# A gated mLSTM and S5 layer on eight cores: small products in column groups, the key bias summed by VectorE, a three-bank block table, h formed later

## The chip, the cores and the metric

One Trainium2 chip, all eight NeuronCores, one launch. Each core has TensorE (PE), VectorE (DVE), ScalarE (ACT), GpSimd (POOL) and SyncE (SP), which here issues nearly all DMAs. The metric is device microseconds of the slowest core.

## The reference

One layer of a decoder for a prompt of 512 tokens and 8 single-token samples, width 1024, followed by a final norm:

```
h = RMSNorm(x);  proj = h @ w_in + b_in  ->  q, k, v, o | i, f gate logits | u | gA, gB
A: mLSTM, 4 heads of 256:  C = decay C + w k v^T,  n = decay n + w k
   y = (w_inter q C + sum(w_intra (q.k) v)) / max(|w_inter q n + sum(w_intra q.k)|, exp(-m))
B: S5: 32 groups of 16 channels, 64 complex states each: s_t = a s_{t-1} + B u_t, y = Re(C s) + D u, GELU, GLU
x = x + (sig(gA) W_a(sig(o) norm(yA)) + sig(gB) W_b(yB)) W_out
x = x + (silu(hf w1) * (hf w3)) w2,  hf = RMSNorm(x);  y = RMSNorm(x)
```

The samples start from given states C, n, m and s; the prompt starts from zero. New states of both are outputs too. All is float32.

## The kernel before

Each core owns 64 prompt tokens and one sample (65 rows, `T`) for the outputs, and one eighth of the new matrix states. The prompt is rolled so that a core's own tokens are the last 64 of 512 slots; the 448 before them (`PAST`) are its past, masked where they aren't. Slots 512 to 519 are the samples, the core's own first.

**Weights** come as 140 units of 128x1024 float32 (512 KB), in the order u (2), q (8), u (2), absorbed k (8), o (8), gate B (8), v (8), gate A (8), head output (8), GLU (2), B output (4), out (8), then 66 units of the feed-forward part. SyncE's queue issues them in a ring of 6 buffers, later up to 25, each load after the last use of its buffer (`unit_used`). A unit is either *whole*, used in float32 by four matmul records of 512 columns, or *split*: ScalarE casts it to a high part (L580), VectorE subtracts to get the low part (L894), and TensorE adds three products of the parts (L1288), six records. The splits are written into the order of both engines by hand, as `ahead(n)`. No planner orders the work: each engine's stream is written out, and semaphores join them. ScalarE's and VectorE's streams are therefore queues: what stands behind a wait waits too.

**Start.** x arrives as features by slots (`h_features`); VectorE multiplies by the norm's gain (`x_gained`, L911), ScalarE squares. TensorE multiplies the gained x by the gate weights, 36 columns wide, once over 512 slots and once over 8 (L1328, L1329), then sums squares (L1336, L1337), then forms the S5 input u for all slots, four units (`project_u`, L1344, L1345). VectorE scales by the reciprocal root (`take_u`, L935 to L938).

**Middle.** q for the own rows (`dense`), its transposes; the small products of gate rows (`smalls`, L1373 to L1380); then q times the key bias, 8 products with a bias column spread over 128 stationary columns (L1389). Instead of forming k, the kernel absorbs the key weights into q: two units a head give `q_absorbed_tokens`, copied by VectorE and ScalarE (`take_gs`, L1051, L660), transposed by TensorE (`turn_g`, L1308) and copied again (`take_g`). Meanwhile VectorE forms powers times B (`cmul`), ScalarE spreads them (L653) and TensorE transposes them into the *block table* of the S5 scan, eight steps through two PSUM banks, copied in turn by ScalarE (L675) and VectorE (L1066). ScalarE also stacks u by its place in steps of four (`stack`, L617). The block table times the stacked u gives the *block states* of 16 pairs (L1440), again through two banks, copied by VectorE (L1078) and ScalarE (L687).

**Scan and scores.** With all block states copied, GpSimd runs the scan alone (`s5_scan`). TensorE forms scores from h of all slots (L1450; h is written over x at L1022 and L1024), the o gate, the weighted sums (L1473), gate B, then the numerators: eight value units (L1492), the sample's part from its old C with a q that is padded with zeros to 65 columns (L1499), and the value bias times the sum of weights (L1500). Then gate A, the keys (L1514), the samples' values (L1529, L1530), the matrix state (L1535) and the S5 outputs, which need the scan (L1540, L1544), in column groups:

```
mm(ps[r:r + 32, 3, T * c:T * c + T], CZ[:, part, q, :], XS[:, part, q, NB:NX], start=part == 0, stop=part == 1)
```

The rest is head output, GLU, B output, out and the feed-forward part.

## Time and profile before

| | us |
|---|---|
| median of 3 runs | 384.14 (382.65 to 399.03) |
| the profiled execution, its own time | 378.93 |
| its span on the slowest core (core 5) | 377.1 |
| spans of the eight cores | 367.3 to 377.1 |
| busy: TensorE, VectorE, ScalarE, GpSimd | 352.5, 239.7, 199.2, 133.5 |
| DMA, mean over the span | 229 GB/s |

All rows are of core 5. Times are counted from the first instruction of the core. The profiled execution's time stands some 5 us under the median of the other runs; sums of rows are to be set against 378.93, and differences may be carried to the median. A matmul record is one pass; a float32 product is two records. Records of matmuls overlap, so a rate is read from their starts and not from their durations.

### The profile page before, as it was taken

What the parts mean: (1) busy time and instruction counts of PE and PEld (TensorE: products, weight loads), DVE (VectorE), ACT (ScalarE), POOL (GpSimd) and SP (SyncE); (2) the same over time, 40 slices, a digit from 0 to 9 for tenths busy, and PEclk for the clock granted to TensorE, in tenths of its full rate; (3) what the DMA queues carried; (4) which work ended last, traced back from release to release, by engine and by line L of the source; (5) the groups of instructions that cost most, each with busy time, mean ns of one, the idle gap of its engine ahead of it and who ended that gap; (6) DMA issues with size and microseconds to landing.
All of it is one profiled execution on the core that took longest, in us unless ns stands there. A gap on an engine that the chain in (4) does not pass through costs nothing.

```text
span 377.1 us, 4506 instructions; the slowest of 8 cores (367.3 to 377.1 us)
## 1 busy us (share of the span) xinstructions
PE 352.5 (93%) x1649; PEld 222.4 (59%) x1649; DVE 239.7 (64%) x328; ACT 199.2 (53%) x284; POOL 133.5 (35%) x188
## 2 busy tenths in 40 slices
PE   7899999894999999989999999999999999999993
PEld 5287388553788558546445585664545554545571
DVE  2768598983426557340525753488668888797884
ACT  2746663877345055130436343517378767576774
POOL 2578420000019999899999910001000000000001
PEclk9899999698899999999999999998999999999998
DMA  7963872094209397299569319679999999999960
GB/s 180 325 202 105 272 255 84 3 274 169 56 23 280 96 311 269 95 294 299 204 209 334 129 32 309 278 210 246 342 322 335 317 336 321 345 311 332 350 260 28
DMA packets 23186, 86.19 MB, mean 229 GB/s; under 512 B 2688, under 2 KB 2944, under 8 KB 22524
## 3 DMA queue, kind: packets, MB, share of 16 engines
q1 hardware_dynamic: 22654, 84.46, 69.2%
q0 software_dynamic: 288, 1.22, 0.8%
q8 instruction: 13, 0.21, 0.3%
q10 hardware_dynamic: 222, 0.23, 0.2%
q14 instruction: 9, 0.07, 0.1%
HBM read 84.41 MB, written 1.48 MB: 228 GB/s over the span
## 4 chain that ended last, share of the span: by engine, by line
PE 64%; DMA 20%; DVE 9%; ACT 4%; issue 2%; SPq 0%; DVEq 0%; ACTq 0%
PE ps L1288 22%; DMA w<-wst 17%; PE ps L1286 8%; DVE w_low L894 4%; PE ps L1450 4%; PE ps L1492 4%; PE ps L1473 4%; PE ps L1440 3%; DMA h_features<-xt 2%; PE ps L1514 2%; ACT w_high L580 2%; PE ps L1535 2%; PE ps L1328 2%; PE ps L1345 2%; PE ps L1344 2%
## 5 line engine op out<-in xcount | busy, mean ns | idle before, releaser
L894 DVE TENSOR_TENSOR w_low<-w,w_high 128x1024 fp32r<-128x1024 f32 x105 | 137.7, 1327 | 72.2 <-ACT w_high L580 71.2
L580 ACT CAST w_high<-w 128x1024 fp32r<-128x1024 f32 x105 | 108.8, 1048 | 85.7 <-DMA w<-wst 68.5
L1288 PE MATMUL ps<-w_high,rows_high 128*65 128x512 f32 (+1 forms) x124 | 51.2, 413 | 1.3 <-DVE w_low L894 1.2
L1288 PE MATMUL ps<-w_high,rows_low 128*65 128x512 f32 (+1 forms) x124 | 47.0, 379 | 0.0
L1288 PE MATMUL ps<-w_low,rows_high 128*65 128x512 f32 (+1 forms) x124 | 46.9, 378 | 0.0
L459 POOL TENSOR_TENSOR tree_product<-s_states,abar_powers 128x896 f32<-128x896 f32 (+11 forms) x16 | 20.7, 1292 | 58.1 <-ACT s_states L687 56.9
L877 POOL TENSOR_TENSOR x_normed<-x,g_final 65x512 f32<-65x512 f32 x1 | 1.3, 1260 | 109.7 <-DVE x L1258 109.7
L1288 PEld LDWEIGHTS ps<-w_high,rows_high 128*65 128x65 f32 x124 | 16.9, 136 | 17.9 <-DVE w_low L894 5.6
L463 POOL TENSOR_TENSOR s_states<-s_states,tree_product 128x896 f32<-128x896 f32 (+11 forms) x16 | 25.4, 1587 | 1.3
L462 POOL TENSOR_TENSOR tree_product<-tree_product,tree_cross 128x896 f32<-128x896 f32 (+11 forms) x20 | 22.5, 1127 | 1.6
L1288 PE MATMUL ps<-w_high,h_own_high 128*65 128x512 f32 x42 | 20.1, 480 | 3.0 <-DVE w_low L894 3.0
L1288 PEld LDWEIGHTS ps<-w_low,rows_high 128*65 128x65 f32 x124 | 16.8, 135 | 10.3 <-issue 2.6
L1288 PEld LDWEIGHTS ps<-w_high,rows_low 128*65 128x65 f32 x124 | 16.8, 135 | 10.3
L617 ACT COPY u_by_step<-u_before 32x224 f32<-32x224 f32 x32 | 18.9, 592 | 5.4 <-DVE u_own L938 4.7
L1286 PE MATMUL ps<-w,h_features 128*65 128x512 f32 x44 | 20.5, 594 | 0.0
L1288 PE MATMUL ps<-w_high,hidden_high 128*65 128x512 f32 x44 | 17.8, 404 | 1.9 <-DVE w_low L894 1.3
L1345 PE MATMUL ps<-x_gained,w 128*128 128x256 f32 x64 | 19.1, 379 | 0.0
L1344 PE MATMUL ps<-x_gained,w 128*128 128x257 f32 x64 | 19.1, 380 | 0.0
L1288 PE MATMUL ps<-w_low,hidden_high 128*65 128x512 f32 x44 | 17.3, 393 | 0.0
L1288 PE MATMUL ps<-w_high,hidden_low 128*65 128x512 f32 x44 | 17.2, 392 | 0.0
L1288 PE MATMUL ps<-w_high,h_own_low 128*65 128x512 f32 x42 | 16.5, 394 | 0.0
L1288 PE MATMUL ps<-w_low,h_own_high 128*65 128x512 f32 x42 | 16.5, 392 | 0.0
(360 smaller groups left out, 611.1 us busy)
## 6 DMA issues: line engine op xcount, KB each, us to landing
w<-wst SPq DMA_DIRECT2D x140, 512.0 KB, 13.3
x_tokens<-xtok SPq DMA_DIRECT2D x1, 2048.0 KB, 10.4
h_features<-xt SPq DMA_DIRECT2D x3, 512.0 KB, 9.2
c_own_sample<-c_own SPq DMA_DIRECT2D x1, 1024.0 KB, 8.6
v_part_weights<-wv_part SPq DMA_DIRECT2D x1, 1024.0 KB, 10.7
c_part_samples<-c_part SPq DMA_DIRECT2D x1, 1024.0 KB, 9.6
out_cs<-c_part_samples POOLq DMA_DIRECT2D x1, 1024.0 KB, 10.1
q_absorbed_tokens<-bias_gates SPq DMA_DIRECT2D x2, 260.0 KB
```

The lines of the kernel that those rows point to most:

```text
L459: own.add(tt(prod, frm, a_re, ALU.mult))
L462: own.do(tt(prod, prod, cross, ALU.add))
L463: own.do(tt(to, to, prod, ALU.add))
L580: act.copy(WH[HIGH_IN[i]][:], W[SLOT[n]][:]).then_inc(hi_ready, 1)
L617: own.add(act.copy(by_pair[32 * j:32 * j + 32, q, cs, 0:NB], uP[32 * q:32 * q + 32, cs, j:PAST:STEP]))
L894: return tt(to, whole, high.bitcast(F32), ALU.subtract)
L1286: return mm(out, rows[2], w[:, cols], start=start, stop=stop)
L1288: last = mm(out, rows[r], w[part][:, cols], start=start and t == 0, stop=stop and t == 2)
L1344: mm(ps[:, 4 + c % 2, 0:U_HALF], w[:, P * k:P * k + P], XG[:, k, 0:U_HALF], start=k == 0, stop=k == KC - 1)
L1345: last = mm(ps[:, 6 + c % 2, 0:PAST + T - U_HALF], w[:, P * k:P * k + P], XG[:, k, U_HALF:PAST + T], start=k == 0, stop=k == KC - 1)
L1450: last = mm(out, hT[:, k, P * i:P * i + P], G[:, k, :, 0:OWN], start=k == 0, stop=k == KC - 1)
L1473: last = mm(ps[:, 4 + k // 2 % 2, 256 * (k % 2):256 * (k % 2) + 256], XT[:, i, P * k:P * k + P], E[:, i, :], start=i == 0, stop=i == SC - 1)
```

## The change

- The gate products run as two halves of 260 slots in two column groups of one bank (partitions 0 to 35 and 64 to 99). The sums of squares move into the first u unit, after its fourth step. TensorE no longer waits for the raw gates before the root columns. VectorE takes the gates before the first u.
- q times key bias: VectorE multiplies and adds in pairs (`qprod`, `qsum`), and TensorE sums over partitions with one product by ones, after the first head's two absorbed units. VectorE's last `cmul` comes after its copy of that product and after `take_gs(0)`; its first one moves ahead of the unit split in the gate rows.
- x arrives in a buffer of its own (`x_features`). The own rows of h get a tensor (`h_own`). h for all slots is formed in place over `x_gained`, one of eight pieces per even block state, and the norms after it.
- The block table goes through three banks. Eight copies that stack u go from ScalarE before the table to both engines inside the block states; block 8 waits for them.
- The sample's part of the numerators is one column of q by C, in four column groups inside the value units, copied by VectorE to a row beside the value bias, and added with it by one product a head with two rows. The padded q and its memset go. C_PART and the next buffers wait for `num_done` 2.
- The samples' values run as four quarters of 64 columns in four column groups.

```
-                mm(ps[0:36, 2, :], WG[:, k, :], XG[:, k, 0:SEQ], start=k == 0, stop=k == KC - 1)
-                last = mm(ps[0:36, 3, 0:NS], WG[:, k, :], XG[:, k, SEQ:SLOTS], start=k == 0, stop=k == KC - 1)
+                mm(ps[0:36, 2, 0:HALF], WG[:, k, :], XG[:, k, 0:HALF], start=k == 0, stop=k == KC - 1)
+                last = mm(ps[64:100, 2, 0:HALF], WG[:, k, :], XG[:, k, HALF:SLOTS], start=k == 0, stop=k == KC - 1)
...
-            pe.wait_ge(sq2_ready, 1)
...
+            def squares():
+                pe.wait_ge(sq2_ready, 1)
...
+                    if (c, k) == (0, 4):
+                        squares()
...
-            pe.wait_ge(gates_raw, 1)
...
-            for h in range(H):
-                for e in range(NE):
-                    i = NE * h + e
-                    last = mm(ps[:, 7, T * h:T * h + T], cv("b_k")[:, i:i + 1].broadcast_to([P, P]), qT[:, i, :], start=e == 0, stop=e == NE - 1)
-            last.then_inc(qbk_done, 1)
...
+                if h == 0:
+                    pe.wait_ge(q_ready, 3)
+                    mm(ps[:, 7, 0:H * T], ones[:], qsum[:].rearrange("p h t -> p (h t)"), start=True, stop=True).then_inc(qbk_done, 1)
...
-                if n >= 2:
-                    pe.wait_ge(t_act if n % 2 == 0 else t_dve, n // 2)
+                if n == 2:
+                    pe.wait_ge(smalls_ready, 1)
+                if n >= 3:
+                    pe.wait_ge(t_act if n % 2 == 1 else t_dve, (n - 3) // 2 + 1)
...
+                if q == 8:
+                    pe.wait_ge(stacked, 4)
...
-            pe.wait_ge(h_ready, 2)
+            pe.wait_ge(h_ready, KC)
...
+                if k == 2:
+                    pe.wait_ge(c_in, 16)
+                    for d in range(NE):
+                        for h in range(H):
+                            last = mm(ps[32 * h:32 * h + 1, 3, 0:DH], qw[:, h, d:d + 1], C_OWN[:, NE * h + d, :], start=d == 0, stop=d == NE - 1)
+                    last.then_inc(num_done, 1)
...
+            pe.wait_ge(s_ready, 1 + H)
             for h in range(H):
-                for d in range(NE):
-                    mm(head_out(h), QW[:, NE * h + d, :], C_OWN[:, NE * h + d, :], start=False, stop=False, skip_group_check=True)
-                last = mm(head_out(h), Wsum[0:1, h, :], BR[:, DH * h:DH * h + DH], start=False, stop=True, skip_group_check=True)
+                last = mm(head_out(h), Wst[0:2, h, :], BR[:, DH * h:DH * h + DH], start=False, stop=True, skip_group_check=True)
...
-                mm(ps[0:NS, 6, P:P + DH], hT[:, k, SEQ:SLOTS], WV[:, k, :], start=k == 0, stop=False)
+                for j in range(4):
+                    mm(ps[32 * j:32 * j + NS, 6, P:P + 64], hT[:, k, SEQ:SLOTS], WV[:, k, 64 * j:64 * j + 64], start=k == 0, stop=False)
```

VectorE's order after the change:

```
+            ahead(N_KT + 2)
+            take_u(3)
+            own.do(tt(qprod[:], qT[:], bc(cv("b_k"), 2, [P, KC, T]), ALU.mult))
+            pairs = qprod[:].rearrange("p (h e) t -> p h e t", e=NE)
+            tt(qsum[:], pairs[:, :, 0, :], pairs[:, :, 1, :], ALU.add).then_inc(q_ready, 1)
             ahead(N_KT + 4)
-            take_u(3)
+            dve.wait_ge(qbk_done, 1)
+            dve.tensor_copy(qbk[:], ps[:, 7, 0:H * T]).then_inc(qbk_ready, 1)
+            take_gs(0)
             cmul(BC[:, :, :, 0:2, :].rearrange("p q c j n -> p q c (j n)"),
                  BC[:, :, :, 2:4, :].rearrange("p q c j n -> p q c (j n)"),
                  pw[:, 1, 0, :], pw[:, 1, 1, :], pn[:, 1, :], 32, bc_ready)
-            tt(hT[:, :, 0:PAST], XG[:, :, 0:PAST], bc(rb[:, 0:PAST], 1, [P, KC, PAST]), ALU.mult).then_inc(h_ready, 1)
...
             for q in range(0, PAIRS, 2):
                 dve.wait_ge(xs_done, q + 1)
                 dve.tensor_copy(XS[:, :, q, :], bank((2, 7)[q % 2], NX, 2)).then_inc(xs_dve, 1)
+                if q == 6:
+                    stack_one(1, 3, 3).then_inc(stacked, 1)
+                elif q < 6:
+                    own.add(stack_one(1, 3, q // 2))
+                k = q // 2
+                tt(hT[:, k, :], XG[:, k, :], rb[:], ALU.mult).then_inc(h_ready, 1)
...
+            dve.wait_ge(num_done, 1)
+            for h in range(H):
+                dve.tensor_copy(BR[0:1, DH * h:DH * h + DH], ps[32 * h:32 * h + 1, 3, 0:DH]).then_inc(s_ready, 1)
```

ScalarE's, in the same place: `stack(1, 2)` and `stack(1, 3)` leave its order after the second absorbed head; four `stack_one` come after its copies of block states 1, 3, 5 and 7, and its wait for h before the table goes.

## Rows read from the trace of the kernel before

**Rows 1.** The page: TensorE's busy time, share of the span, instructions.

```profile
PE 352.5 (93%) x1649; PEld 222.4 (59%) x1649; DVE 239.7 (64%) x328; ACT 199.2 (53%) x284; POOL 133.5 (35%) x188
```

**Rows 2.** The chain of waits, near the end: start, length, what.

```profile
308.73 19.91 DMA w<-wst
```

**Rows 3.** Stages: length, busy of five engines, granted clock, DMA share, GB/s.

```profile
66.60:73.50 6.90, 6.43 (x21) 4.40 (x21) 6.87 (x7) 6.26 (x9) 0.00 (x0) 0.51 0.00 0
...
90.50:97.40 6.90, 5.61 (x25) 4.70 (x26) 2.75 (x5) 2.94 (x6) 0.00 (x0) 0.51 0.01 3
...
330.00:360.00 30.00, 28.36 (x139) 16.67 (x138) 25.47 (x23) 21.37 (x23) 0.00 (x0) 1.00 0.99 336
```

**Rows 4.** TensorE's timeline at the start: start, length, line, what, records.

```profile
18.59 0.44 PE L1336 MATMUL ps<-s_states,ones 128*128 128x72 f32 x2
...
19.67 0.60 PE L1344 MATMUL ps<-x_gained,w 128*128 128x257 f32 x2
20.10 0.60 PE L1345 MATMUL ps<-x_gained,w 128*128 128x256 f32 x2
```

**Rows 5.** VectorE's timeline, the last two pieces of gained x.

```profile
15.38 0.89 DVE L911 TENSOR_SCALAR x_gained<-h_features,column_params 128x520 f32<-128x520 f32 x2
```

**Rows 6.** SyncE's queue, the issue of the first weight unit.

```profile
3.54 0.43 SPq L512 DMA_DIRECT2D w<-wst  x1
```

**Rows 7.** DMA issues in 3.4 to 3.9: count, size, us to landing.

```profile
w<-wst SPq DMA_DIRECT2D x1, 512.0 KB, 12.4
```

**Rows 8.** TensorE's timeline, small products to block states.

```profile
64.60 1.13 PE L1380 MATMUL ps<-minus_max_and_m_own,row_params 4*128 4x128 f32 x8
67.06 3.68 PE L1389 MATMUL ps<-q,column_params 128*128 128x65 f32 x16 [1.33 <-DVE u_own L938]
70.54 3.33 PE L1286 MATMUL ps<-w,q 128*65 128x512 f32 x4
73.17 0.93 PE L1288 MATMUL ps<-w_high,rows_high 128*65 128x512 f32 x1
...
77.87 0.65 PE L1308 MATMUL ps<-column_params,q_absorbed_tokens 65*128 65x65 f32 x8
...
91.79 5.73 PE L1425 MATMUL ps<-column_params,bbar_powers 128*128 128x128 f32 x24 [5.14 <-ACT block_table L675]
...
98.84 11.85 PE L1440 MATMUL ps<-u_by_step,block_table 128*128 128x177 f32 x64 [0.82 <-DVE q_absorbed L1055]
```

**Rows 9.** ScalarE's timeline, 72 to 88 us.

```profile
72.00 3.83 ACT L653 COPY bbar_powers<-bbar_compact 64x2048 f32<-64x2048 f32 x2
...
76.81 0.58 ACT L660 COPY q_absorbed_tokens<-ps 65x512 f32<-65x512 f32 x1
...
83.14 4.87 ACT L617 COPY u_by_step<-u_before 32x224 f32<-32x224 f32 x8
```

**Rows 10.** VectorE's timeline, 66 to 100 us.

```profile
66.92 1.22 DVE L991 TENSOR_TENSOR bbar_tmp<-bbar_compact,abar_powers 128x1024 f32<-128x1024 f32 x1
...
70.53 3.88 DVE L1022 TENSOR_TENSOR h_features<-x_gained,rstd_all 128x3584 f32<-128x3584 f32 x1
...
99.71 0.53 DVE L1078 COPY s_states<-ps 128x354 f32<-128x354 f32 x1 [0.49 <-PE ps L1440]
```

**Rows 11.** TensorE's timeline, numerators to S5 outputs.

```profile
180.75 1.03 PE L1499 MATMUL ps<-c_own_sample,q_sample_padded 128*65 128x256 f32 x4
...
186.93 0.58 PE L1505 MATMUL ps<-ones,den 1*65 1x1 f32 x8
...
211.00 3.62 PE L1529 MATMUL ps<-v_part_weights,h_features 128*8 128x256 f32 x16
...
215.07 7.41 PE L1535 MATMUL ps<-k_weighted,x_tokens 128*128 128x128 f32 x64
222.41 1.19 PE L1544 MATMUL ps<-s_states,c_blocks 128*32 128x65 f32 x64
```

**Rows 12.** GpSimd's timeline, the scan's last instruction.

```profile
215.13 1.13 POOL L494 COPY s_final<-s_states 128x64 f32<-128x64 f32 x1
```

More of the change, by code:

```diff
@@ L687, in _ @@
                 act.copy(XS[:, :, q, :], bank((2, 7)[q % 2], NX, 2)).then_inc(xs_act, 1)
+                if q == 7:
+                    stack_one(1, 2, 3).then_inc(stacked, 1)
+                elif q < 7:
+                    own.add(stack_one(1, 2, q // 2))
             act.wait_ge(smalls_ready, 1)
@@ L928, in _ @@
             dve.wait_ge(high_ready, H_OWN_PARTS)
[L929 removed]
+            low(HL[:], hO[:], HH[:]).then_inc(low_ready, 1)
             dve.wait_ge(rb_ready, 1)
             def take_u(c):
+                if c:
+                    own.settle()
+                    dve.wait_ge(u_ready, c)
                 dve.wait_ge(unit_used, AT_U[c] + 1)
@@ L938, in take_u, with cmul @@
                 ts(uO[:, c, :], u_raw[:, PAST:], cv("b_u")[:, c:c + 1], None, ALU.add).then_inc(u_ready, 1)
+            def cmul(out, src, a_re, a_im, a_ni, n, done=None):
+                m = [x[:, :, :, 0:n] for x in bt]
+                b4, b3 = [P, PAIRS, 2, n], [P, PAIRS, n]
+                own.add(tt(m[0], src, a_re.unsqueeze(2).unsqueeze(3).broadcast_to(b4), ALU.mult))
+                own.add(tt(m[1][:, :, 0, :], src[:, :, 1, :], bc(a_ni, 2, b3), ALU.mult))
+                own.do(tt(m[1][:, :, 1, :], src[:, :, 0, :], bc(a_im, 2, b3), ALU.mult))
+                if done is None:
+                    own.do(tt(out, m[0], m[1], ALU.add))
+                else:
+                    tt(out, m[0], m[1], ALU.add).then_inc(done, 1)
```

170 lines of the change are left out of this document (80 added, 90 removed).

## The prediction

> **What bounds the kernel now.** I read the granted clock by stage first, then the chain of waits, then the timelines of TensorE, VectorE and ScalarE around each edit, then GpSimd. TensorE is busy 93% of the span and its timeline has few holes [rows 1]; so time taken out of TensorE's stream counts, unless another chain is right behind it. Three such chains matter. The first is the handing of the B table and the absorbed queries through VectorE and ScalarE between 66 and 98 us: TensorE stood 5.14 us before the block table [rows 8]. The second is GpSimd's scan, which starts when the last block state is copied out and ends at 216.3, while TensorE asks for it at 222.41, so it has 6.1 us in hand [rows 11, 12]. The third is the weight stream: in 330 to 360 us the DMA engines are at 0.99 and the chain of waits runs through weight loads for 19.91 us on end [rows 2, 3]. That part moves a fixed amount after a fixed release, so it shifts with what comes before; it doesn't absorb a shift.
>
> **The change, part by part, in us of the slowest core's trace.**
>
> *Gates.* Today the last gate product ends when the squares start, at 18.59 [rows 4]. Two records of 257 columns take 0.43, thus 0.84 ns a column [rows 4], and a gate step of 520 columns takes 0.87. In two column groups side by side it takes 0.44. The last gained x is ready at 15.38 + 0.89 = 16.27 [rows 5], so the gates end at 16.8. The first S5 weight unit was issued at 3.54 and landed 12.4 later, at 15.9 [rows 6, 7], so it doesn't hold the next product. The squares move inside that product, which costs them nothing and makes the reciprocal root 1.6 later; TensorE asks for it only after two S5 units. Gain 1.8, passed on through the query projection, whose one wait on a weight load starts from TensorE's own release and moves along.
>
> *Key bias.* The small products end at 64.60 + 1.13 = 65.73, and the first absorbed unit starts at 70.54: 1.33 of wait and 3.68 of products go [rows 8]. In their place stands one 260-column product of 0.43. By itself this would be 4.3 more, 6.1 with the gates.
>
> *What is late next.* I think this gain is lost at once. In the new order VectorE waits for that product and copies it before it takes the first absorbed rows (0.4 and 0.6) and only then forms the last half of the B powers (3.7, from 66.92 to 70.6 [rows 10]). ScalarE waits for these, spreads them (3.83), splits a weight unit (1.0) and takes its half of the absorbed rows (0.58) [rows 9]. TensorE can't transpose before that. Counted from the end of the small products, now at 63.9: whole unit 1.7, split unit 1.4 (18 passes of split units ran from 73.17 to 77.87, six at the full clock are 1.4), key bias 0.4 + 0.2 until seen, VectorE 4.7, ScalarE 5.5; sum 13.9, so 77.8. The first transposes of today start at 77.87 [rows 8]. The memset that leaves GpSimd lay far ahead of the scan. The 5 us by which VectorE is relieved (the 3.88 for h [rows 10] and the norms) and the first B product moved into a hole of VectorE (3.1 at about 40) don't help here, since they aren't on that chain. The granted clock was 0.51 in 66.6 to 73.5, after the small products with their short work, and again in 90.5 to 97.4, after the 5.14 stall [rows 3]. Now TensorE stands some 6 us before 77.8, so I expect the lower level (1.2 GHz) here instead: 0.8 for the first two units, 1.5 for the units after the stall. The transposes start at 78.6.
>
> *Block table.* From the first transposes to the end of the table's first eight, today 77.87 to 91.79 - 5.14 = 86.65, it is 8.8; with the low clock 10.3, thus 88.9. The stall goes: it is ScalarE's eight copies of 4.87 [rows 9], of which four move to VectorE and all eight behind the table. With a third bank the last six blocks are paced by copies of 0.6 to 0.7 on two engines, 3.8 for the six where 5.73 stands [rows 8]; last transposes and copies 1.0. The block products start at 93.7 instead of 98.84: 5.1 earlier.
>
> *Block states.* Today 64 records take 11.85 [rows 8], and two blocks turn in 1.49 because each bank waits for its copy of 0.53 [rows 10]. VectorE gets a copy of 32x224 (0.59 on ScalarE [rows 9]; I take 0.35) and a piece of h (3.88 over 3584 columns, so 0.6 for 520) per two blocks: 0.45 + 0.35 + 0.6 = 1.4, just under 1.49. So no loss on average, but the cover is gone; at 0.53 + 0.59 + 0.7 it would be 1.8, 0.3 more for each of eight turns. Block 8 must now wait for ScalarE's copy of block 7 and its stacked piece, 1.1; the first score product waits for the last piece of h, 0.8. Sum 2.0 with slack; of it 1.2 ahead of the scan. Scores start 3.1 earlier, the scan 3.9 earlier.
>
> *Samples' numerators.* From 180.75 to 186.93, 6.18 [rows 11]. New: 16 records of 256 columns in four groups between value units, and four pairs of 0.43. The trace has column groups already: the S5 outputs, 64 records of 65 columns on 32 stationary columns each, took 1.19 [rows 11]; at 0.84 ns a column one after the other they would take 3.5. So the packing gives three times: 16 x 0.217 / 3 = 1.2 at most, 1.0 taken, plus 1.9. Gain 3.3. VectorE's four added copies wait for the third value unit and stand ahead of splits that ScalarE starts only at the end of that stage, so nothing waits; the weight queue's wait on these products keeps its place.
>
> *Samples' values.* 211.00 to 215.07, 4.07 [rows 11]. New: 72 records of 64 columns, at 1.19/64 = 18.6 ns each, 1.3. Gain 2.7; the weighted keys behind it are ready just then.
>
> *The two ends.* Not less than nothing packed (the row of 0.84 ns a column), not more than four times.
>
> The Trainium skill, "TensorE: Matmul & The Clock Gate", Part 3: Packing small matmuls, says that a weight load overlaps running products only when the row group differs, which speaks against these three packings, all of one row group. The 1.19 us for 64 weight loads and products of one row group disagrees; by the page's rule the sum would be that of the rival "no overlap" below.
>
> **Sum.** 3.1 + 3.3 + 2.7 = 9.1 when TensorE asks for the scan, at 213.3. The scan ends at 216.3 - 3.9 = 212.4, just in time; it caps the gain at 10.0. Behind it come the same units at the same rates. The profiled execution took 378.93 (span 377.1), the median of the runs shown is 384.14. So 369.8 by the first, and 384.14 - 9.1 = 375.0 by the second, which I forecast.
>
> **Rivals.**
> *No overlap.* The groups run one after the other. Gates give 0, the numerators 16 x 0.217 + 1.9 = 5.4 against 6.18, the values 72 x 54 ns = 3.9 against 4.07. 9.1 - 1.8 - 2.5 - 2.5 = 2.3: 381.8. Against it the S5 outputs; for it that 36 and 65-column operands differ from those. Chance 0.10.
> *A heavier block stage.* VectorE's turn is 1.8, 2.4 over eight turns, and the stall before the first transposes costs 2 more in clock and late casts: gain 4.7, 379.4. For it speaks how little slack the turn has. Chance 0.18.
> *The weight stream doesn't shift.* DMA share is 0.99 late [rows 3]; if the loads freed by the earlier stages only queue, 2 is left: 382. Against it are the holes in the stream before, which follow TensorE's releases. Chance 0.08.
> *The low clock stays.* Slower. If stall and small products leave TensorE at half rate from 63 until the block states are done (as it was in 90.5 to 97.4 on end), units and transposes cost some 9 more and the block states 5; the scan starts 10 later than today, 4 beyond its 6.1 in hand, and the time is 388. It decides from a scan start 6.1 late. Against it: after each low stretch busy work brought the clock back. Chance 0.06.
> *More.* The first transposes at full clock and the table faster, up to what the scan allows: 373. Chance 0.08.
> *The forecast*, 372.5 to 377.5: 0.48. What I haven't seen, in either direction: 0.02.
>
> **Numbers.** A measurement of this kernel can tell about 2% (7.7) from no change. Below 376.5 lie most of the forecast (0.43), all of "more" and 0.03 of the heavier stage: 0.54. Slower by over 2%, from 391.8, is reached by the low clock where it also holds through the scores: 0.04, with the unseen 0.05. Within 2%: 0.41. The range 372.0 to 381.5 leaves out the low clock, half of "no overlap" and most of the stream that doesn't shift.
>
> **What would show it.** Gates end at 16.8; a wait of TensorE of some 6 us, released by ScalarE's copy of absorbed rows, near 72 to 78; no wait for the block table; block products from 93.7, scores from 107.4; a hole of about 1 at block 8. The numerators take 2.9 in all, the samples' values 1.3. The forecast is wrong if the first transposes start well before 77 (the B powers weren't on the chain), if the scan is waited for, or if TensorE in 330 to 360 waits more for splits than today.

## Result and the profile after

The changed kernel took 399.51 us (median; 397.29 to 400.43), before taken beside it 390.65 (382.65 to 399.03); the ratio is given as 1.0433 [1.0334, 1.0533]. The forecast was 375.0. This number can't be read without one fact. In the profiled execution of the changed kernel cores 0 and 1 were granted a TensorE clock of 0.81 for some 160 us, and in each of its six executions one to three such pairs of cores have a mean clock of 0.88 to 0.90, where the other cores have 0.95 to 0.97. I call such a pair slowed. It also happens to before: of 57 executions in the experiments with one such pair, 49 were 11 to 19.5 us longer than the undisturbed ones (all: 4.5 to 24.9), and with both pairs of a die it was up to 42 us. The ratio of 1.0433 is 400.0, the mean of two executions with two pairs slowed, over 383.4, the mean of the two shorter ones of before, so it is no price of the change. With executions that have such a pair left out, the same kernel measured on two other occasions gives 0.9962 [0.9925, 0.9999] and 0.9967 [0.994, 0.9994] (after_again, after_third): it is 0.4% faster, 1.4 us, where 9.1 was forecast. So two things are to be explained: 7.7 us of gain that did not come, and the clock.

The spans and clocks of the cores of the profiled execution:

```profile
core 0: 395.5 us, clock 0.891
core 1: 391.3 us, clock 0.896
core 2: 374.7 us, clock 0.971
...
core 5: 375.1 us, clock 0.962
```

Cores 0 and 1 are 16 and 20 us longer than the median of the other six (372.1 to 378.9). Stages of core 0 (length, busy of the five engines, granted clock, DMA share, GB/s):

```profile
109.00:114.00 5.00, 4.35 (x20) 3.89 (x21) 4.33 (x5) 4.96 (x19) 4.27 (x4) 1.00 0.70 203
...
120.00:140.00 20.00, 19.26 (x66) 11.54 (x65) 13.01 (x15) 3.38 (x3) 19.53 (x11) 0.81 0.51 150
...
260.00:274.00 14.00, 14.00 (x55) 7.91 (x55) 9.36 (x16) 3.27 (x4) 0.56 (x1) 0.81 0.73 156
275.00:290.00 15.00, 14.89 (x66) 8.06 (x64) 11.28 (x18) 6.16 (x8) 1.07 (x2) 1.00 1.01 333
```

The clock falls 4.5 us into the score products and comes back after 274 us. It is neither of the two levels that before showed in [rows 3]. Core 2, on the same die, at the same time:

```profile
120.00:140.00 20.00, 20.00 (x83) 12.97 (x83) 13.14 (x20) 5.82 (x7) 19.53 (x11) 1.00 0.69 215
```

For the steps of the forecast I read core 5, as in the rows of before; it was not slowed. TensorE's timeline (start, length, line, what, records, idle before and its releaser), which answers to [rows 4, 8, 11]:

```profile
17.05 0.64 PE L1350 MATMUL ps<-x_gained,gate_weights 128*36 128x260 f32 x1
17.62 1.22 PE L1368 MATMUL ps<-x_gained,w 128*128 128x257 f32 x2
...
65.08 1.13 PE L1403 MATMUL ps<-minus_max_and_m_own,row_params 4*128 4x128 f32 x8
66.15 2.96 PE L1307 MATMUL ps<-w,q 128*65 128x512 f32 x4
70.94 0.60 PE L1436 MATMUL ps<-q_by_b_k_sum,ones 128*128 128x260 f32 x2
81.75 1.10 PE L1329 MATMUL ps<-column_params,q_absorbed_tokens 65*128 65x65 f32 x8 [7.46 <-issue]
...
91.83 1.94 PE L1449 MATMUL ps<-column_params,bbar_powers 128*128 128x128 f32 x16
94.34 1.99 PE L1449 MATMUL ps<-column_params,bbar_powers 128*128 128x128 f32 x16 [0.57 <-DVE block_table L1067]
...
97.64 6.04 PE L1466 MATMUL ps<-u_by_step,block_table 128*128 128x177 f32 x32 [0.82 <-DVE q_absorbed L981]
104.83 5.93 PE L1466 MATMUL ps<-u_by_step,block_table 128*128 128x177 f32 x32 [1.15 <-ACT u_by_step L620]
111.44 7.14 PE L1476 MATMUL ps<-q_absorbed,x_gained 128*128 128x256 f32 x32 [0.67 <-issue]
...
173.47 1.04 PE L1524 MATMUL ps<-c_own_sample,q_sample 128*1 128x256 f32 x16
...
183.22 1.94 PE L1530 MATMUL ps<-values_rows,rows_weights 2*65 2x256 f32 x8
185.00 0.58 PE L1535 MATMUL ps<-ones,den 1*65 1x1 f32 x8
...
210.87 1.08 PE L1560 MATMUL ps<-v_part_weights,x_gained 128*8 128x64 f32 x64
212.15 7.41 PE L1568 MATMUL ps<-k_weighted,x_tokens 128*128 128x128 f32 x64
219.49 1.19 PE L1577 MATMUL ps<-s_states,c_blocks 128*32 128x65 f32 x64
```

The products that replace others in the numerators and the samples' values took the time forecast. But TensorE stands 7.46 us before the first transposes, and the scores start at 111.44, later than in before:

```profile
110.53 7.07 PE L1450 MATMUL ps<-q_absorbed,h_features 128*128 128x256 f32 x32
```

The two engines that TensorE waits for, VectorE first, then ScalarE, which answers to [rows 9, 10]:

```profile
71.58 0.43 DVE L1054 COPY q_b_k<-ps 128x260 f32<-128x260 f32 x1 [3.99 <-PE ps L1436]
...
72.52 1.21 DVE L953 TENSOR_TENSOR bbar_tmp<-bbar_compact,abar_powers 128x1024 f32<-128x1024 f32 x1
...
74.97 1.23 DVE L959 TENSOR_TENSOR bbar_compact<-bbar_tmp,bbar_tmp 128x1024 f32<-128x1024 f32 x1
```

```profile
76.29 3.82 ACT L660 COPY bbar_powers<-bbar_compact 64x2048 f32<-64x2048 f32 x2 [7.10 <-DVE bbar_compact L959]
...
81.08 1.06 ACT L667 COPY q_absorbed_tokens<-ps 65x512 f32<-65x512 f32 x2
```

VectorE idles 3.99 us for the key-bias product and only then forms the B powers; ScalarE idles 7.10 us for these, and TensorE for ScalarE. The clock that goes with it (stages of core 5):

```profile
12.20:19.10 6.90, 5.32 (x20) 2.38 (x21) 5.30 (x11) 5.26 (x10) 3.14 (x11) 0.51 1.02 338
...
77.10:87.30 10.20, 5.55 (x15) 2.54 (x16) 5.63 (x13) 7.26 (x8) 0.00 (x0) 0.50 0.19 69
...
186.00:189.00 3.00, 3.00 (x6) 1.06 (x5) 1.77 (x4) 1.37 (x2) 2.77 (x6) 0.56 0.22 89
```

The last of these is new too: it lies right behind the pairs that add the numerators and the small products of the denominator (183.22 to 185.6), and at the same place in before the clock is 1.00 on every core.

On cores 2, 4 and 7, and for 0.6 us on core 3, there is a wait that before had on no core. Core 7, TensorE and GpSimd:

```profile
205.18 7.41 PE L1568 MATMUL ps<-k_weighted,x_tokens 128*128 128x128 f32 x64
218.36 1.98 PE L1577 MATMUL ps<-s_states,c_blocks 128*32 128x65 f32 x64 [5.77 <-POOL s_final L498]
```

```profile
218.06 0.24 POOL L498 COPY s_final<-s_states 128x64 f32<-128x64 f32 x1
```

TensorE was ready at 212.6, 4.1 us sooner than on core 7 of before (216.65), and stands 5.77 us for the scan. The scan itself, from its first to its last instruction, took 108.4 us on this core, and 105.8 in before.

### The profile page after: what moved, and what is told of

Same layout as the page of the kernel before. It is cut to its first block, busy times and chain, and to the rows that moved or that the text cites. A ratio compares the mean times of both kernels' runs of the same rounds, so it can differ in the third digit from the quotient of the medians.

```text
span 395.5 us, 4601 instructions; the slowest of 8 cores (372.1 to 395.5 us)
## 1 busy us (share of the span) xinstructions
PE 366.4 (93%) x1689; PEld 227.9 (58%) x1689; DVE 250.6 (63%) x346; ACT 196.9 (50%) x280; POOL 131.5 (33%) x187
## 4 chain that ended last, share of the span: by engine, by line
PE 64%; DMA 21%; DVE 6%; issue 4%; ACT 3%; SPq 0%; DVEq 0%; ACTq 0%
DMA w<-wst 19%; PE ps L1309 19%; PE ps L1307 9%; PE ps L1518 4%; PE ps L1499 4%; PE ps L1476 4%; PE ps L1368 4%; PE ps L1369 4%; PE ps L1544 2%; PE ps L1568 2%; PE ps L1466 2%; DVE w_low L900 2%; ACT w_high L584 2%; DMA x_features<-xt 2%; PE ps L1584 1%
## 5 line engine op out<-in xcount | busy, mean ns | idle before, releaser
L1309 PE MATMUL ps<-w_high,rows_high 128*65 128x512 f32 (+1 forms) x124 | 53.0, 427 | 1.0 <-DVE w_low L900 0.8
L1307 PE MATMUL ps<-w,h_own 128*65 128x512 f32 x44 | 23.9, 679 | 0.0
L467 POOL TENSOR_TENSOR s_states<-s_states,tree_product 128x896 f32<-128x896 f32 (+11 forms) x16 | 23.4, 1464 | 1.3
L1309 PE MATMUL ps<-w_high,h_own_high 128*65 128x512 f32 x42 | 22.0, 523 | 1.9 <-DVE w_low L900 1.9
L466 POOL TENSOR_TENSOR tree_product<-tree_product,tree_cross 128x896 f32<-128x896 f32 (+11 forms) x20 | 20.0, 1002 | 1.6
L1368 PE MATMUL ps<-x_gained,w 128*128 128x257 f32 x64 | 20.0, 394 | 0.0
L620 ACT COPY u_by_step<-u_before 32x224 f32<-32x224 f32 x28 | 16.7, 595 | 5.0 <-DVE u_own L947 4.4
L1309 PE MATMUL ps<-w_low,h_own_high 128*65 128x512 f32 x42 | 17.9, 427 | 0.0
L1309 PE MATMUL ps<-w_high,h_own_low 128*65 128x512 f32 x42 | 17.9, 427 | 0.0
```

The costliest lines, as they stand in the source:

```text
L466: own.do(tt(prod, prod, cross, ALU.add))
L467: own.do(tt(to, to, prod, ALU.add))
L620: return act.copy(by_pair[32 * j:32 * j + 32, q, cs, 0:NB], uP[32 * q:32 * q + 32, cs, j:PAST:STEP])
L1307: return mm(out, rows[2], w[:, cols], start=start, stop=stop)
L1309: last = mm(out, rows[r], w[part][:, cols], start=start and t == 0, stop=stop and t == 2)
L1368: mm(ps[:, 4 + c % 2, 0:U_HALF], w[:, P * k:P * k + P], XG[:, k, 0:U_HALF], start=k == 0, stop=k == KC - 1)
```

## The experiments

The table below is worked out from the timelines of the profiled executions without a slowed pair: the median over the eight cores of the time at which a step starts. "Wait" counts the cores on which the S5 outputs start more than 7.5 us after the attention state's products, thus wait for the scan, by 0.2 to 10 us (7.3 is the products' own time). "Scan" is how long the scan lasted.

```
               smalls  1st turn  table  blocks  scores  numer. end  state  S5 out  wait   scan
before          60.8     76.6    84.1    96.7   108.4     184.4     212.2   219.5    0   105.3
after_again     61.7     80.6    90.4    96.3   110.0     183.4     208.9   218.7    5   107.2
after_third     61.1     79.9    89.8    95.6   109.4     182.6     207.5   217.5    5   107.2
groups_only     61.9     77.4    84.8    97.2   108.9     181.9     208.1   217.3    8   107.2
bc_first        61.2     74.1    81.5    87.3   101.1     176.0     201.3   209.2    3   105.8
h_early         61.3     76.5    86.3    92.1   104.9     177.2     201.8   213.3    7   107.4
h_norm_early    61.7     77.6    87.3    93.2   106.0     178.9     204.3   214.6    7   108.1
scan_short      60.7     79.9    89.6    95.4   109.2     180.9     207.0   214.4    0    86.3
clock_kept      61.7     74.3    81.7    87.5   101.3     176.6     202.4   210.1    4   106.3
scan_norm       61.3     73.8    81.2    87.1   100.8     173.0     198.7   209.6    7   107.8
scan_late       61.0     73.4    80.8    86.6   100.4     172.9     197.8   214.4    8   106.6
norm_late       60.7     77.2    84.6    97.1   108.8     185.3     212.9   220.2    2   105.9
```

Ratios below are of executions without a slowed pair, to those of before on the same chip.

### The changed kernel again, and its column groups alone

**after_again** is the changed kernel. 

> The changed kernel itself, timed in five rounds beside the kernel before. In its trace cores 0 and 1 were granted 0.81 of the clock from 114 to 274 us and took 395.5 and 391.3, the other six 372 to 379. Theory A: which pairs of cores fall to 0.81 is a matter of the chip and the moment and not of the change; then the kernel before shows such pairs as often, its median is 397 to 399 too, and the ratio is 1.00 to 1.01. Theory B: the change makes the cores fall to 0.81 more often; then the changed kernel has such a pair in nearly every execution and the one before in half or less, and the ratio of undisturbed executions is about 1.04. On undisturbed cores both theories give 375 to 376 against 373 to 374.

Measured: 0.9962 [0.9925, 0.9999]; 9 of 13 executions had a slowed pair (median 397.8 us against 380.8), of before 3 of 23. The shares are those of theory B here, but not in after_third below. Both theories had the undisturbed kernel 2 us slower than before, and it is 1.4 faster.

**groups_only** is before with these parts alone:

```
+                if k == 2:
+                    pe.wait_ge(c_in, 16)
+                    for d in range(NE):
+                        for h in range(H):
+                            last = mm(ps[32 * h:32 * h + 1, 3, 0:DH], qw[:, h, d:d + 1], C_OWN[:, NE * h + d, :], start=d == 0, stop=d == NE - 1)
...
+                for j in range(4):
+                    mm(ps[32 * j:32 * j + NS, 6, P:P + 64], hT[:, k, SEQ:SLOTS], WV[:, k, 64 * j:64 * j + 64], start=k == 0, stop=False)
```

> The kernel before with only the samples' numerators and values in column groups. TensorE's stream is 3.2 shorter in the numerators and 2.8 in the values (the changed kernel showed both), so TensorE asks for the scan up to 6 earlier; but the scan keeps its start, and on the eight cores of the trace of before it had 0.8 to 6.2 us in hand. Theory: undisturbed cores gain only what the scan has in hand, 1 to 6 us at the S5 outputs, median 3. Rival: the column groups themselves cost later (clock, weight stream) and nothing is gained at the end. If the low clock of pairs of cores comes from the groups, it is as frequent here as in the changed kernel.

Measured: 0.9946 [0.9915, 0.9977], and 0.9984 [0.9955, 1.0013] when repeated (groups_again): 0.6 to 2 us of the 6 that the products lost. TensorE's timeline, core 4:

```profile
172.07 1.04 PE L1498 MATMUL ps<-c_own_sample,q_sample 128*1 128x256 f32 x16
...
208.94 1.08 PE L1534 MATMUL ps<-v_part_weights,h_features 128*8 128x64 f32 x64
...
217.84 1.19 PE L1551 MATMUL ps<-s_states,c_blocks 128*32 128x65 f32 x64 [0.20 <-POOL s_final L493]
```

The products cost what was forecast; the state's products start 4.1 us sooner than in before (table), the S5 outputs 2.2, and all eight cores wait for a scan that started no sooner and lasted 1.9 us longer. Why it lasts longer no run tells.

The groups have a price of their own on TensorE. In the three microseconds from 1 us after the start of the denominator's small products the granted clock was 0.50 to 0.64 on 4 of 8 cores here, on 5 in groups_again, on 4 each in after_again and after_third, and 1.00 on all cores of before and norm_late. Where it fell, the whole and the split unit of gate A that follow took 7.5 to 7.6 us together, and 5.9 elsewhere. So on about half of the cores 1.6 us of the 3.3 gained in the numerators are given back at once. What went before the fall were the four products with two rows and the denominator's products of one column.

The complement, the changed kernel with the numerators and values of before (rest_only), doesn't fit into SBUF, so no run has the rest of the change alone.

### The last complex product first

**bc_first**: the changed kernel, VectorE's last `cmul` moved.

```
             tt(qsum[:], pairs[:, :, 0, :], pairs[:, :, 1, :], ALU.add).then_inc(q_ready, 1)
+            cmul(BC[:, :, :, 0:2, :].rearrange("p q c j n -> p q c (j n)"),
+                 BC[:, :, :, 2:4, :].rearrange("p q c j n -> p q c (j n)"),
+                 pw[:, 1, 0, :], pw[:, 1, 1, :], pn[:, 1, :], 32, bc_ready)
             ahead(N_KT + 4)
             dve.wait_ge(qbk_done, 1)
             dve.tensor_copy(qbk[:], ps[:, 7, 0:H * T]).then_inc(qbk_ready, 1)
             take_gs(0)
-            cmul(BC[:, :, :, 0:2, :].rearrange("p q c j n -> p q c (j n)"),
-                 BC[:, :, :, 2:4, :].rearrange("p q c j n -> p q c (j n)"),
-                 pw[:, 1, 0, :], pw[:, 1, 1, :], pn[:, 1, :], 32, bc_ready)
```

> The changed kernel with one thing moved: VectorE forms the last half of the B powers right after the bias sums, ahead of two splits and of its wait for the key bias. In the changed kernel TensorE stood 7.46 us before the first transposes, which began at 78.5 to 81.8. Theory: the B powers behind the bias product are what ScalarE and then TensorE waited for; then the first transposes start at 73 to 76, the granted clock stays high in 75 to 87, block products start 6 to 8 us earlier than in the changed kernel (89 to 91), the scan too, and undisturbed cores end 4 to 7 earlier. Rival: TensorE waited for ScalarE's own queue (its stacking copies and splits); then the transposes move by less than 2.

Measured: one execution of seven had no slowed pair, 370.7 us where before had 382.2. Repeated twice: 0.9738 [0.9684, 0.9792] (bc_again) and 0.9737 [0.9702, 0.9772] (bc_third), 10 us faster than before and 8.7 faster than the changed kernel, from three moved lines, where I had expected 4 to 7. The block products start at 87.3, sooner than my 89 to 91. TensorE, core 7:

```profile
73.75 0.68 PE L1329 MATMUL ps<-column_params,q_absorbed_tokens 65*128 65x65 f32 x8 [0.45 <-issue]
...
81.16 1.94 PE L1449 MATMUL ps<-column_params,bbar_powers 128*128 128x128 f32 x16
...
86.97 6.05 PE L1466 MATMUL ps<-u_by_step,block_table 128*128 128x177 f32 x32 [0.82 <-DVE q_absorbed L981]
...
100.78 1.53 PE L1476 MATMUL ps<-q_absorbed,x_gained 128*128 128x256 f32 x6 [0.67 <-issue]
...
209.44 1.90 PE L1577 MATMUL ps<-s_states,c_blocks 128*32 128x65 f32 x64 [3.86 <-POOL s_final L498]
```

VectorE ends the B powers 8.2 us sooner than on core 5 of the changed kernel, in the time in which it idled, and ScalarE spreads them before TensorE needs anything:

```profile
66.73 1.22 DVE L959 TENSOR_TENSOR bbar_compact<-bbar_tmp,bbar_tmp 128x1024 f32<-128x1024 f32 x1
```

```profile
68.28 3.83 ACT L660 COPY bbar_powers<-bbar_compact 64x2048 f32<-64x2048 f32 x2
```

The wait, 7.46 on core 5 of the changed kernel, is 0.45. 

> The kernel of bc_first once more, on the same chip as the three beside it, for two things. Its time of undisturbed executions against before: 0.97 (371 against 382.5), if the chain theory's 11 us hold on another day. And how often a pair of cores falls to 0.81: 6 of 7 executions where it was first run, on a chip on which before had 3 of 23; on the chip of pause and h_early before had 6 of 21. It is the reference for the shares of the other three.

 

> The kernel of bc_first a third time, as the reference on the same chip for scan_late2 and scan_norm. Undisturbed time 0.97 of before. Share of executions with a pair of cores at 0.81 so far: 6 of 7 and 2 of 6.

**h_early** and **h_norm_early** put work of VectorE back to where before had it, on top of bc_first: h (shown), then also the four norm products, right behind it.

```
             dve.tensor_copy(qbk[:], ps[:, 7, 0:H * T]).then_inc(qbk_ready, 1)
+            for k in range(KC):
+                tt(hT[:, k, :], XG[:, k, :], rb[:], ALU.mult).then_inc(h_ready, 1)
             take_gs(0)
```

> bc_first, with h formed in place early: the 8 products x_gained times rb (128x520 each, 3.9 us together in the row of before) stand on VectorE right after the copy of the key-bias sum, where the kernel before had them, not between the drains of the block products. Nothing is left out. Theory D (forming h beside the block products brings on the 0.81 clock): at most 2 executions in 10 have a pair of cores under 0.93; median 371 to 374. Theory C (the missing hole ahead of the block products): most executions still have such a pair, median 388 to 392, the undisturbed ones 370 to 373 as in bc_first.

 

> h_early with the four products ones times norm_columns (3.8 us on VectorE, beside the first score products in the changed kernel) moved back to where before had them too, right behind h. Nothing is left out. VectorE is then idle at the start of the scores, as in before. Theory F (the 0.81 level comes when VectorE, ScalarE and GpSimd are all at work at the first score products): the share of such executions falls to that of before, time of undisturbed executions 372 to 375. Theory E (something else): share as in bc_again.

Measured: 0.9887 [0.9841, 0.9933], undisturbed executions 373.8 us as expected, and 0.9904 [0.9869, 0.9939], 378.5, above the expected 372 to 375: the 4.96 us of h stand ahead of the absorbed rows, the first transposes are 2.4 and 3.5 us later than in bc_first, the table about 5. So h formed late is worth 1.5 to 1.7% here. Slowed pairs: 4 of 10, 5 of 12, no clear fall.

### The scan as the bound

**scan_short**: the changed kernel without the scan's first step.

```
-                    s5_step(eng, own, i, pr, x[:, :, :, 1:n:2], x[:, :, :, 0:n:2], n // 2)
+                    if i > 2:
+                        s5_step(eng, own, i, pr, x[:, :, :, 1:n:2], x[:, :, :, 0:n:2], n // 2)
```

> The changed kernel without the first of the scan's steps (the combination of neighbouring block states, the largest operations of GpSimd; the states are then not those of the reference). In the profile after, the scan of 102 operations ends within 0.2 us of the S5 output's start on 4 of 8 cores, At + 11 to 13 us in place of At + 7.3. Theory (the GpSimd scan is the bound that took the gain of the column groups): the S5 output starts 7.3 us after the attention state's products on all cores, the cores that waited start it up to 6 us sooner, and undisturbed executions take 375 to 378 against 380 to 382 of the changed kernel. Rival (the weight stream ends the kernel anyway): S5 output earlier, end of the kernel within 1 us of before.

Measured: 0.9924 [0.9887, 0.996]. TensorE of core 1, which asks at 217.85 and finds the scan done at 197.5 (GpSimd's row):

```profile
217.85 1.18 PE L1578 MATMUL ps<-s_states,c_blocks 128*32 128x65 f32 x64
```

```profile
196.33 1.13 POOL L499 COPY s_final<-s_states 128x64 f32<-128x64 f32 x1
```

No core waits any more (table), the median core's S5 outputs come 3 to 4 us sooner, but the kernel gains only 0.4% over the changed kernel, 1.5 us: in the profiled execution of after_again the core that ends last, core 0, is one that did not wait. The theory holds for the waiting cores, the rival for most of the time.

### The clock at the start

**clock_kept**: bc_first with fillers after every gate step but the last.

```
-                if k == 0:
+                if k < KC - 1:
                     keep_clock(7, 3)
```

> bc_first with three 128x128 filler products after each of the first 7 gate steps, not after the first alone. Theory: the granted clock stays 1.0 through the gate products (it was 0.5 from 9 to 16 us in bc_first), the gates end 1 us sooner and the mark of the root column 0 to 1.3 us sooner; undisturbed time 369.5 to 371. Rival: the landings of x set the gate steps, nothing moves (370.7). A second rival: more filler makes the third level more frequent; it is frequent already.

Measured: 0.9853 [0.9789, 0.9917], no better than bc_first. TensorE, core 0:

```profile
15.40 0.94 PE L1341 MATMUL ps<-ones 128*128 128x128 f32 x6
...
18.27 0.70 PE L1368 MATMUL ps<-x_gained,w 128*128 128x257 f32 x2
```

The clock stays at 1.00 from 9 to 19 us on seven of eight cores, but each round of fillers takes 0.94 us of the queue and the gates end no sooner: the first S5 product starts at 18.3 on the median core, in bc_first at 17.4. The theory's gain did not come. As the fillers themselves now set the pace (a round every 1.43 us for two gate steps), the run doesn't tell what the clock alone is worth, nor whether the landings of x do.

### What brings on the level of 0.81

All of these are bc_first with one edit, but for norm_late (before) and after_scan_late (the changed kernel).

**pause**: TensorE waits for GpSimd ahead of the block products.

```
+            pool.wait_ge(gt_done, H)
+            own.do(pool.memset(lt[:], 0.0))
+            tt(lu[:], lt[:], lt[:], ALU.add).then_inc(zero_ready, 1)
...
+            pe.wait_ge(zero_ready, 3)
```

> The changed kernel with the last complex product moved ahead (as in bc_first), and in it a pause of TensorE of about 4.5 us ahead of the block products: GpSimd does one memset and one sum of 128x1024 once the absorbed queries are turned, and TensorE waits for it. Nothing is left out. The profiled execution of bc_first runs at the full clock from 71 us through the scores at 101; the kernel before had a wait of 5.14 us at 91.8 in this stretch. Theory C (the third clock level of 0.81 comes when TensorE goes into the dense score products without a hole shortly before): executions with a pair of cores at a granted clock under 0.93 fall from 6 in 7 (bc_first) to at most 2 in 10, and the median is 371 plus 4.5 = 375 to 376. Theory D (it comes from VectorE and ScalarE forming h and stacking beside the block products) and theory E (something else in the change): still most executions with such a pair, median 391 to 394.

Measured: 0.9844 [0.9797, 0.9891]; the wait was 3.20 us; 6 of 8 executions had a slowed pair. The missing hole is not it.

**norm_late**: before with its norm products moved behind the drains of the block states. 

> The kernel before with one edit: the four products ones times norm_columns (3.8 us on VectorE) are moved from the place ahead of the first copy of the absorbed queries to behind the drains of the block states, beside the first score products, where the changed kernel has them. Theory F: executions with a pair of cores under 0.93 become more frequent than in before on the same chip, 1 in 2 or more. Theory E: as often as in before. Its time without such pairs: the copies of the key bias and of the absorbed queries come 3.8 us sooner, before's TensorE wait at 77 was 0, so no change to 1 us less.

Measured: 1.0001 [0.9971, 1.0031], 0 of 12. VectorE, core 5:

```profile
109.01 0.87 DVE L1077 TENSOR_SCALAR norms_spread<-ones,norm_columns_by_token 128x128 f32<-128x128 f32 x4
```

The scan starts at 109.79 on this core, so the four products ran ahead of it and took 0.87 us, as they take about 0.88 in before (the 3.8 of the expectation is the changed kernel's), not 3.78 beside it. This run thus didn't put the load of the changed kernel in place and clears nothing. What speaks against theory F is h_norm_early: 5 of 12 with VectorE's norm products out of the way.

**scan_late** (twice), **scan_norm** (twice), **after_scan_late**: the scan held (in scan_norm by `norm_ready` in place of `sc_done`).

```
             pool.wait_ge(xs_act, PAIRS // 2)
+            pool.wait_ge(sc_done, 1)
             s5_scan(pool, own, slice(0, PAIRS), scan_pool)
```

> bc_first with GpSimd's scan held until the first half of the score products is done, about 7.5 us later. Nothing is left out. Theory F: GpSimd is idle at the first score products, the share of executions with a pair under 0.93 falls to that of before. Theory of the scan as the bound: the S5 outputs start at the scan's end on all cores, 4 to 7 us later than in bc_first, and undisturbed executions take 375 to 378. If the scan does not bind: 371.

 

> The kernel of scan_late again (GpSimd's scan held until half of the score products are done). It had 0 of 7 executions with such a pair where the kernels without the hold had 38 of 74 on four chips together. Theory G (the fall comes when GpSimd's scan starts together with the score products of the changed order): again at most 1 in 8, median 377 to 379. Rival (0 of 7 was chance, as norm_late had 0 of 12 with nothing held): the share of bc_third.

 

> bc_first with the scan held until VectorE's four norm products beside the first score products are done, about 4.6 us instead of 7.5. Nothing is left out. Theory G: few such pairs as in scan_late2, and the time 3 us less than its 377.9: 374 to 376. If it is the length of the hold that counts, the pairs come back. The scan as the bound: the S5 outputs start 4 to 5 us later than in bc_first on the cores where the scan ended last.

 

> The changed kernel itself with the scan held until half of the score products are done. Nothing is left out. Theory G: the share of executions with a pair of cores at 0.81 falls from 9 of 13 to at most 1 in 8, so that the median falls from 397 to 384 to 388 although each execution's scan, which bound already, ends 7 us later (undisturbed executions 380.8 plus 4 to 7 us). Rival: the share stays above one half on the chips where it was, median 400.

Measured: scan_late 0.9905 [0.987, 0.9941] and 0.994 [0.9917, 0.9964] with 0 of 7 and 1 of 12 slowed; after_scan_late 1.0189 [1.0152, 1.0226] with 0 of 6; scan_norm 0.9802 [0.9766, 0.9838] with 0 of 6, at 371.3 us against the 374 to 376 expected. The time follows the scan: GpSimd and TensorE of core 4 in scan_late,

```profile
107.60 2.79 POOL L463 TENSOR_TENSOR tree_product<-s_states,abar_powers 128x896 f32<-128x896 f32 x1 [53.67 <-PE ps L1477]
```

```profile
214.13 1.98 PE L1578 MATMUL ps<-s_states,c_blocks 128*32 128x65 f32 x64 [9.74 <-POOL s_final L498]
```

The last round put it to the test on one chip. 

> The changed kernel once more, to have its share of executions with a pair of cores at 0.81 on the same chip as scan_norm2 and groups_again. So far 9 of 13 and 6 of 6. Theory G: a third or more of its executions again, the others at 0.996 of before.

 

> The kernel of scan_norm again (scan held until the four norm products are done). The four kernels with a held scan had 1 such execution in 31, those of the same order without the hold on the same two chips 10 in 26. Theory G: at most 1 in 8 again, and the time 0.980 of before. Rival (the share depends on the chip and the hour, not on the hold): the share of after_third.

 

> The kernel of groups_only again (before with the sample's and the values' products in column groups, nothing of the new order of the block table). It had 0 of 10 where before had 3 of 23. If the share depends on the order of the work ahead of the scores, it is that of before here too, at most 1 in 4, and the time is 0.995 of before.

Measured: after_third 2 of 13, scan_norm2 4 of 7 (undisturbed 0.9727 [0.9679, 0.9776]), groups_again 2 of 12, before 3 of 23. So the changed kernel as it is was slowed no more often than before on this chip, and scan_norm, which held its scan by 1.0 us only (101.17 to 102.16 on core 3), did not prevent it. Counted over all executions of the experiments, it was 23 of 142 with the order of before, 49 of 101 with the new order, and 1 of 25 with the new order and the scan held by 7 us, beside 12 of 39 without the hold on the same two chips. Since these shares change from chip to chip and hour to hour by as much (the changed kernel had 6 of 6, 9 of 13 and 2 of 13), this is a hint, not a cause, and the hold costs 6 to 8 us in each undisturbed execution (378.1 against 371.8 us on one chip, 376.1 against 368.4 on the other). What brings the level on stays open.

## Why the prediction was wrong

The steps that failed are three: the gain at the gates, which was to carry through to the block products; the worth of the column groups, taken as if TensorE's clock and the length of the scan would stay as they were; and the slack of the scan, read on one core. The sign of the result came from none of them.

- **The sign** came from the level of 0.81 in pairs of cores, for which the prediction had no term: its rival "the low clock stays" was about the half rate, was priced from the scan's start, and gave 388. No run ties the fall to a part of the change, so I can't call it the change's price.
- **Where 9.1 us went, on core 5.** TensorE was to ask for the scan at 213.3 and asks at 219.49. Of these 6.2 us, 2.3 were lost up to the end of the small products, 0.8 in the chain before the first transposes, 0.8 in the block table, 0.1 in the block states and 2.2 between the scores and the S5 outputs.
- **Gates, -1.8: failed.** The groups do run side by side (two records of 260 columns start 0.01 us apart), but the granted clock was 0.51 from 12.2 to 19.1, so the last two steps took twice as long and the gates ended at 17.7, not 16.8. The first S5 unit, its first products at the half clock, lost 0.7 more, and a wait of 0.52 us for VectorE's split at 46.4 most of the rest: small products end at 66.2, not 63.9, and so later than in before (65.7). From 12.2 to 15 us before had the half clock on 2 of 8 cores, and from 15 us on it was back to 0.95 and 1.00 there; after, after_again and bc_first had 0.50 to 0.63 on 20 of 24. Whether the groups, which halve TensorE's busy time there, bring it on was not tested by itself.
- **Key bias and what is late next: right mechanism, start too early.** From the small products' end the chain was put at 13.9, with the low clock 14.7, and took 15.5 (81.75 - 66.2). VectorE's 4.7 and ScalarE's 5.5 came out (71.5 to 76.2, 76.2 to 81.7); the units ahead of the key bias took 4.8 where 3.9 stood. With the later start the first transposes came at 81.75, not 78.6.
- **Block table, -5.1: nearly right in itself, late by what stood before it.** From the first transposes to the block products it was to take 15.1, the half clock counted in, and took 15.9, where before took 21.0. The stall went, as forecast. But the block products start at 97.64, not 93.7, a gain of 1.2: 3.1 of the 3.9 lost came with the late start. bc_first, in which ScalarE and TensorE no longer stand behind that chain, has the block products 9.4 us sooner than before on the median core.
- **Block states, +2.0: right.** 13.8 us from first block to first score against 11.7, with the hole of 1.15 at block 8.
- **Numerators -3.3 and values -2.7: right in size** (1.04 + 1.94 = 2.98 in place of 6.18; 1.28 in place of 4.07), **wrong in worth.** From scores to S5 outputs core 5 gains 3.8, not 6.0: the clock of 0.56 behind the numerators costs 1.7 of it (the two gate units there take 7.6 in place of 5.9), and the waits for VectorE's splits are 0.9 longer (3.9 in place of 3.0), of which some 0.4 come back elsewhere. groups_only has them alone and gains 0.6 to 2 us.
- **The cap of 10.0: failed.** It was read on core 5 of before, whose scan ends 6.1 us ahead of TensorE's request [rows 11, 12]. The others had 0.7 (core 4) to 6.2, cores 2 and 7 2.0 and 2.2. Core 4 of before, TensorE and GpSimd:

```profile
215.18 1.18 PE L1544 MATMUL ps<-s_states,c_blocks 128*32 128x65 f32 x64
```

```profile
213.33 1.12 POOL L494 COPY s_final<-s_states 128x64 f32<-128x64 f32 x1
```

  The prediction's own numbers, 9.1 less for TensorE and 3.9 for the scan, would have made this core wait 4.5 us. In the event the scan started 0.2 to 0.8 us later than in before on the median core (0.1 on core 5), not 3.9 earlier, and lasted 107.2 us in place of 105.3, a length that the prediction held fixed. So it binds on 5 of 8 cores, which the prediction had named as a sign of being wrong, and scan_short puts its worth at 1.5 us.
- **The end.** From the S5 outputs to TensorE's last product before takes 148.3 us on the median core, after_again 149.8, after_third 150.3, bc_first and its repeats 151.1, 150.0 and 148.7. "The same units at the same rates" so missed by 1.5 to 2 us in the changed kernel. This need not be the change's doing: norm_late, which asks for the scan as late as before, has 150.4. The prediction's rival of the weight stream that doesn't shift gave 382, near the undisturbed 381, but bc_first's 10 us at the end show that the stream does shift; the match is luck.

The Trainium skill, "TensorE: Matmul & The Clock Gate", Part 3, has the rule that the prediction set against the rows (a weight load overlaps running products only in another row group). It is not what these did: 64 weight loads and products of one row group took 1.08 us, where the products alone, one after the other at 0.84 ns a column, would take 3.4.

## What to carry to other kernels

When a product is moved off one engine, follow the program order of the engine that takes it: here one wait put ahead of an unrelated 3.7 us of VectorE's work cost 8.7 us, and moving three lines gave them back. Products made short can lower the granted clock of what follows them: look at the stretch behind a packed group, not only at the group. Don't hold the length of a parallel chain fixed when the work beside it moves. Read the slack of a parallel chain on every core, not on the slowest, for the smallest one waits first. A time taken on all cores needs each core's granted clock beside it before its sign is believed.

## What the runs showed of the hardware

**A third clock level, in pairs of cores.** Of the 77 executions in which cores had a mean clock under 0.93, all had whole pairs, (0, 1), (2, 3), (4, 5) or (6, 7): one pair in 60, two in 16, three in 1. In the traces of after and pause both cores of a pair fall within 0.3 us of each other, each on its own time axis and 4 to 5 us after its score products start, and are back after about 160 us. The Trainium skill, "TensorE: Matmul & The Clock Gate", Part 1, describes this level as one of a whole die, from the third core with dense products on. Here cores 2 and 3 of the same die stay at 1.00 from 120 to 140 us beside cores 0 and 1 at 0.81, with dense products on all four; the measurement decides.

**VectorE beside GpSimd.** The four norm products (128x128, one tensor input) with the scan running, in after, and with GpSimd idle, in scan_norm (least, median and greatest duration in ns):

```profile
L1094 DVE TENSOR_SCALAR norms_spread<-ones,norm_columns_by_token x4: 286/992/1749, 109.6 to 112.4; 128x128 f32<-128x128 f32 x4
```

```profile
L1095 DVE TENSOR_SCALAR norms_spread<-ones,norm_columns_by_token x4: 281/282/286, 101.1 to 101.7; 128x128 f32<-128x128 f32 x4
```

Moved beside the scan by the change, they take 3.78 us together in place of 0.88. "SBUF — State Buffer" of the Trainium skill, Who interferes with whom, says that a VectorE instruction in a two-port mode, which this kind can enter, and one of GpSimd hold a shared pair of ports in turn, each for the whole instruction. The trace agrees: beside GpSimd's instructions of 1.81, 0.95 and 0.95 us the last three take 1.75, 0.99 and 0.99. VectorE waited 1.3 us for ScalarE's next cast behind them, so they held up nothing on VectorE's side.
